# Small identity products in front of six TensorE waits in a two-block transformer kernel

**Trace summary.** How to read it: one execution, slowest core, us unless ns; L and a number is a source line. 1 busy time by engine, 2 the same in 40 slices (tenths; PEclk the granted TensorE clock), 3 DMA queues, 4 the chain that set the end, 5 groups by cost and what they waited for, 6 DMA issues and landing times.

```text
span 2480.5 us, 27606 instructions
## 1 busy us (share of the span) xinstructions
PE 2344.2 (95%) x11240; PEld 1943.9 (78%) x11240; DVE 1885.7 (76%) x1903; ACT 1411.9 (57%) x1423; POOL 95.2 (4%) x114
## 2 busy tenths in 40 slices
PE   7999999999999999999899998889999999999997
PEld 6888787887888887887777877768777787787875
DVE  6767757667667766666765457679999999999997
ACT  5445644444444663444554445557777777777775
POOL 0000400000000310000100001000000000000000
PEclk9999999999999999999899998989999999999999
DMA  9665446766674443875436545359989999898994
GB/s 370 263 237 187 136 136 255 286 245 223 268 270 167 168 170 110 321 299 186 162 128 216 190 162 171 118 194 346 330 324 343 327 350 336 323 342 330 345 338 186
DMA packets 84770, 611.50 MB, mean 247 GB/s; under 512 B 9569, under 2 KB 9761, under 8 KB 14865
## 3 DMA queue, kind: packets, MB, share of 16 engines
q1 hardware_dynamic: 79488, 591.50, 64.8%
q0 software_dynamic: 5136, 17.92, 2.3%
HBM read 608.29 MB, written 1.10 MB: 246 GB/s over the span
## 4 chain that ended last, share of the span: by engine, by line
PE 67%; DVE 20%; ACT 6%; DMA 4%; issue 2%; POOL 0%; SPq 0%; DVEq 0%; ACTq 0%; POOLq 0%
PE bank L424 21%; PE bank L426 21%; PE bank L425 21%; DVE w_lo L1404 9%; DMA raw<-in_moe_up 4%; ACT w_hi L1025 3%; PE bank L455 1%; PE bank L566 1%; PE bank L909 1%; DVE hidden L1998 1%; DVE xt_lo L1477 1%; DVE out_lo L1974 1%; DVE ht_lo L2007 1%; PE bank L882 1%; PE bank L884 1%
## 5 line engine op out<-in xcount | busy, mean ns | idle before, releaser
L1404 DVE TENSOR_TENSOR w_lo<-raw,w_hi 128x2048 fp32r<-128x2048 f32 x515 | 1177.2, 2293 | 300.2 <-ACT w_hi L1025 296.7
L1025 ACT ACTIVATE w_hi<-raw 128x2048 fp32r<-128x2048 f32 x515 | 982.1, 1912 | 258.8 <-PE bank L426 221.3
L424 PE MATMUL bank<-w_hi,xt_hi 128*128 128x512 f32 x1744 | 697.7, 400 | 27.9 <-DVE w_lo L1404 14.9
L426 PE MATMUL bank<-w_hi,xt_lo 128*128 128x512 f32 x1744 | 684.6, 393 | 0.0
L425 PE MATMUL bank<-w_lo,xt_hi 128*128 128x512 f32 x1744 | 684.3, 392 | 0.0
L424 PEld LDWEIGHTS bank<-w_hi,xt_hi 128*128 128x128 f32 x1744 | 330.9, 190 | 96.9 <-issue 22.4
L426 PEld LDWEIGHTS bank<-w_hi,xt_lo 128*128 128x128 f32 x1744 | 330.2, 189 | 71.3
L425 PEld LDWEIGHTS bank<-w_lo,xt_hi 128*128 128x128 f32 x1744 | 331.2, 190 | 64.8
L424 PE MATMUL bank<-w_hi,ht_hi 128*128 128x512 f32 x792 | 310.3, 392 | 13.2 <-DVE ht_lo L1432 7.8
L426 PE MATMUL bank<-w_hi,ht_lo 128*128 128x512 f32 x792 | 308.8, 390 | 0.0
L425 PE MATMUL bank<-w_lo,ht_hi 128*128 128x512 f32 x792 | 308.3, 389 | 0.0
(11 more groups left out here) (329 smaller groups left out, 2250.4 us busy)
## 6 DMA issues: line engine op xcount, KB each, us to landing
raw<-in_moe_up SPq DMA_DIRECT2D x176, 1024.0 KB, 6.8
raw<-in_ffn_up SPq DMA_DIRECT2D x88, 1024.0 KB, 8.6
raw<-in_moe_down SPq DMA_DIRECT2D x88, 1024.0 KB, 7.0
raw<-in_mix_in SPq DMA_DIRECT2D x60, 1024.0 KB, 5.0
ada_w<-in_ada SPq DMA_DIRECT2D x32, 1536.0 KB, 6.5
raw<-in_ffn_down SPq DMA_DIRECT2D x44, 1024.0 KB, 6.5
raw<-in_dense_up SPq DMA_DIRECT2D x22, 1024.0 KB, 5.0
raw<-in_mix_out SPq DMA_DIRECT2D x16, 1024.0 KB, 5.1
```

Source lines behind the costliest of these rows:

```text
L424: pe.matmul(dst, hi_l, hi_r, start=start, stop=False, skip_group_check=skip)
L426: return pe.matmul(dst, lo_l, hi_r, start=False, stop=stop, skip_group_check=skip)
L1025: act.activation(hi_unit(n), raw_unit(n), ACT.Copy).then_inc(hi_made, 1)
L1404: dve.tensor_tensor(lo_unit(n), raw_unit(n), hi_unit(n).bitcast(F32), ALU.subtract).then_inc(lo_made, 1)
```

**Starting point.**

| what | value |
|---|---|
| median of 3 runs | 2488.38 us |
| the profiled execution's own time | 2481.77 us |
| its span | 2480.5 us |
| PE busy | 2344.2 us (95%) |
| DVE busy | 1885.7 us (76%) |
| ACT busy | 1411.9 us (57%) |
| mean granted TensorE clock | 0.98 |
| PE's share of the chain that ended last | 67% |

**Task.**

```python
# first block, DEPTH = 2
x = layer_norm(ALPHA * x + 0.5 * swiglu(x, ffn1_w13[l], ffn1_w2[l]), ln_g[l, 0], ln_b[l, 0])
m = mixer(x, ...)        # ends in: y = sigmoid(za) * y_a + sigmoid(zb) * y_b;  return y @ w_out
x = layer_norm(ALPHA * x + m, ln_g[l, 1], ln_b[l, 1])
x = layer_norm(ALPHA * x + 0.5 * swiglu(x, ffn2_w13[l], ffn2_w2[l]), ln_g[l, 2], ln_b[l, 2])
...
# second block, DEPTH = 2
h = modulate(rms_norm(x, norm_mix_g[layer]), sh_m, sc_m)
mix = hybrid_mixer(h, ...)
x = x + gt_m * mix
h = modulate(rms_norm(x, norm_ffn_g[layer]), sh_f, sc_f)
f = swiglu_2(h, ...) if layer % 2 == 0 else moe_swiglu(h, ...)   # 8 experts, 2 for each token
x = x + gt_f * f
```

**Modification.** A helper `keep_on` multiplies the identity with the identity into the first 128 columns of a PSUM bank, n times. Nothing reads these products and no semaphore hangs on them. It is called once after the transposes at the very start (30 products), in front of each layer's mixer output product (24 in each of two layers), and in the second block in front of both token tiles of the first layer and the second tile of the second layer (24 each): 150 products in six rows.

```diff
+        def keep_on(bank, n):
+
+            for _ in range(n):
+                pe.matmul(banks[bank][:, 0:P], ident[:, :], ident[:, :], start=True, stop=True)
+
         def feed_forward_pe(f, x_in, between, first_tile=None):
...
             n = first["out", l]
+            keep_on(7, 24)
             for tile in range(TILES):
...
         def second_block_pe(l):
             for tile in range(TILES):
+                if l == 0 or tile:
+                    keep_on(2, 24)
                 for half in range(2):
...
                     turn_tokens(x, range(4 * half, 4 * half + 4), tile, 2 * tile + half).then_inc(
                         *norm_p.did(("x", tile, half)))
+            keep_on(7, 30)
             for l in range(DEPTH):
```

**Estimate beforehand.** TensorE was taken to set the pace, losing time to half clock behind long waits. Gains of 7.0 us at the start and output products plus 2 us in the second block gave 2479.5 us, range 2474.5 to 2486.

**Outcome.** Run time stayed within half a per cent, down by 0.23%.

The changed kernel takes 2481.06 us (median of 16 runs, 2476.84 to 2489.05) against 2487.16 us for the kernel before (16 runs, 2482.21 to 2492.02). The ratio is 0.9977, 95% interval 0.9969 to 0.9985: 5.7 us faster by the ratio. The profiled execution of the change took 2480.89 us, about its median. The one of the kernel before took 2481.77 us, 5.4 us less than its median, so the two spans (2480.5 and 2479.5 us) differ by less than the kernels do.

What follows compares the result with a forecast made beforehand.

Steps and rivals of the forecast that it cites:

- the sum: Predicted gain: 7.0 us at the start and both output products, plus 2 us for the second block's two layers together.
- The main cause: Long TensorE waits leave its clock at half for the work behind; padding in the wait gives back that slow stretch.
- the length of a row: In the padded waits: 24 products take 2.7 us at full clock, 5.4 at half, fitting waits of 5.30 and 4.78 us.
- 7.0: Gain at three places: 2.4 us at the start, 1.7 in the first layer's output product, 2.9 in the second's.
- The second block's 2 us: Second block: about 2.2 us lost behind 1190 to 1195 us, next layer alike; even chance each, 2 us together.
- the 4.3 that the forecast took from the first: Second block, first layer: 4.32 us of work at clock 0.50 in 1190 to 1195 us; next layer taken as alike.
- almost 3 us idle behind the padding: Second block: padding is followed by almost 3 us idle, eight sparse transposes and another wait, so the clock may fall.
- Nothing behind takes this back: Behind the padded places: weight loads run ahead only as slots come free, so an earlier PE moves them too.
- slower would need padding that overruns: Slower needs half-clock padding overrunning waits, at most 0.6 us each in the output products; chance of slower 0.05.

**Why the prediction was right, and where a step was wrong.**

The forecast was 2479.5 us and 0.70 for a gain of more than 0.2%. The kernel takes 2481.06 us, 5.7 us or 0.23% less than before by the ratio (interval 0.15 to 0.31%), where the sum had 9. That the time itself came within 1.6 us is in part luck: the base of the forecast, 2488.38 us in 3 runs, was 2487.16 us in 16.

- **The main cause was named rightly: the clock held at full behind the waits.** The granted clock behind them went from 0.52, 0.66 and 0.86 to 1.00 at the start and in the two output products, and the five stretches around the padded waits became 7.8 us shorter in the traces. This hangs on full products: with the same number of instructions in the same places but one column to a product, the clock stood at 0.50 behind the waits and the kernel took 16.4 us more than before, against 5.7 less for the change. The output products are the sure part. With full rows there both of their stretches took 17.15 us or less in every trace; without them the first took 18.13 to 19.35 us and the second 19.40 to 19.59. With the rows of the first block alone the kernel took 2479.6 us, 6.7 less than before, no less than the whole change gained.
- **The step that failed is the length of a row.** The forecast took a small product for 0.113 us, from 16 rows of the trace that start within 1.7 us, and a row of 24 for 2.7 us with 2.1 us idle behind it. But such a float32 product is two matrix instructions: the source line has 8 calls where the trace has 16 rows, and the padding appears as 48 for 24. The price was right for an instruction and half of that of a product. A row took 5.5 us and overran the 4.8 us wait, by 0.33 us at each output product (5.50 us instead of 5.17 from the last product ahead to the first one behind); at the start the first real product came 10.38 us behind the first transpose instead of 8.98. So those three places gave 1.1, 1.2 and 2.4 us, 4.8 in all, and not 7.0, and these overruns, 2.1 us, are nearly all that is missing. With half as many products the rows took 2.84 us, ended before their waits did and still held the clock at both output products; that kernel was 8.2 us faster than before.
- **The second block's 2 us are not shown.** The forecast gave each layer an even chance of keeping its clock, 2 us together. Between the two traces the layers gained 0.5 and 2.5 us, but another execution without rows there had the first layer as short as the change has it (29.81 us, against 29.83) and the second only 1.5 us longer (25.87, against 24.40). In the first layer the clock fell once more behind the sparse transposes. In the second it was full for the products that follow, where the kernel before ran 6 us of them at half clock and not the 4.3 that the forecast took from the first; but with the second block's rows alone, of the same length, 4.9 us of them ran at half clock again. The forecast had almost 3 us idle behind the padding, but rows of 5.5 us filled the waits of 4.92 to 5.22 us. An extra row in front of the last wait kept the clock at 1.00 in both layers, and that kernel was only 4.2 us faster than before.
- **"Nothing behind takes this back" and "slower would need padding that overruns" were wrong.** A way to lose time was missed, which does not begin with the clock: added instructions move all later code of TensorE. With 72 small products in front of the six waits the kernel took 2490.05 us, with 75 it took 2477.77. The three products fewer brought two idle times of 5.4 and 4.0 us into the expert stage, without any wait, one of them between two products of a triple. The second block's rows alone went from 2493.98 to 2484.44 us by going from 72 to 75 products. By the ratios the steps are 11.5 and 11.7 us, twice the gain of the change. The change's own place is not free of this: in its trace an idle time of 3.54 us in the expert stage, with the half clock behind it, takes back 4.3 us. With 11 products fewer at the start that idle time was gone and the kernel took 2479.0 us, faster than before by 6.2 us, which the noise does not tell from 5.7.

Between the 7.8 us of the five stretches and the 5.7 us of the timed runs 2.1 us are left, less than the interval of the ratio is wide on both sides together (4.0 us). The idle time among the experts, 4.3 us, is more than that. Clock dips at waits that nobody padded are of that size too: the stretch behind the same 2.8 us wait near 260 us took 13.5, 14.9 or 16.2 us in different executions. How much each makes up in the timed runs was not separated.

**What to carry to other kernels.**

A wait of some 5 us on TensorE costs more than the wait: the products behind it ran at half clock for 3 to 6 us here. A row of unread full products in the wait gave back 1.2 and 2.4 us at the two output products, where TensorE is busy without a gap ahead of the wait, and less surely elsewhere; 2.84 us of them did it as well as 5.5. Count a product in instructions of the trace, not in calls of the source, before you size such a row. And where code with branches follows, a few instructions more or fewer ahead of it can be worth twice the change: compare kernels at the same instruction count, or move the count by a few products each way, before you believe a difference of half a per cent.

**What the runs showed of the hardware that was not expected.**

- Code place. The page of the kernel before has 109 instruction packets of 1.79 MB on one queue, 16.4 KB each; the change, with 600 instructions more, has 111. The expert stage branches on each expert's count, and behind every expert's branches TensorE idles for 1 to 2 us put down to issue (9.9 us over 7, before). In a bad place one becomes 5.4 us, and another of 4.0 us begins 0.9 us behind the start of the first product after a branch. The Trainium skill, in "Runtime: NRT & Kernel Launch", section "Instruction fetch mechanics", says that instructions are refilled in blocks of 16 KiB, 256 instructions, and that a taken branch whose target is outside of what is held forces a fetch before execution can go on. The packets' size agrees with it, and the idle times behind branches and their change between 72 and 75 products fit it. That these idle times are waits for a block is an inference, for the one in a straight row of products above all: no row of the trace names the block. What the runs show is the step with the number of products.
- A product of one column is hardly shorter than one of 128: at full clock its instructions start 0.103 us apart, those of 128 columns 0.111. The row of 48 took 5.99 us with one column (about the last 1.5 us of it at half clock) and 5.52 us with 128, in front of the same output product.
- Rows of one-column products kept PE busy without a gap and did not keep its clock: 1.00 before the row, 0.50 over 382 to 387 us behind it.
- The expert stage tells the place of the code apart from luck: its stretch behind 1840 us took 20.94 or 20.95 us in nine of eleven traces, and 25.27 and 24.77 us in the two with 150 products in six rows.
- The recorded clock can miss a dip: with no row at the start it showed 1.00 over 16 to 21 us in one execution, while the 512-column products started 0.43 us apart up to 18.9 us and 0.23 us apart behind it.
- A row in a wait can make up for being late: in the second block's layer 1 the clock fell before the row, its first part ran at half clock (0.83 over 1490 to 1495 us), and it delayed the next transposes a little, yet the products behind found the clock at 1.00, where the two traces without a row there ran them at half clock for 6.1 and 3.8 us. It did not do so always: with the second block's rows alone they ran at half clock for 4.9 us.
